# A two-layer diffusion trunk: softmax exponentials issued two steps ahead, decays behind a group's first step, and another order of the second layer's input projections

**Trace summary.** How to read it: one execution, slowest core, us unless ns; L and a number is a source line. 1 busy time by engine, 2 the same in 40 slices (tenths; PEclk the granted TensorE clock), 3 DMA queues, 4 the chain that set the end, 5 groups by cost and what they waited for, 6 DMA issues and landing times.

```text
span 2086.0 us, 50444 instructions
## 1 busy us (share of the span) xinstructions
PE 1741.6 (83%) x21836; PEld 1112.7 (53%) x21836; DVE 493.6 (24%) x959; ACT 312.3 (15%) x662; POOL 172.9 (8%) x300
## 2 busy tenths in 40 slices
PE   3799788978699998899988199878689997878993
PEld 1679455645466664466545188555456664444552
DVE  0444444544200000000000545555310000000002
ACT  1232311111000000000000233322100000000001
POOL 4300000000000000000000250000000000000000
PEclk9899778988799999999999599889789999999997
DMA  8742233482047999999995577236547999999995
GB/s 289 182 129 71 81 102 101 164 322 101 16 187 258 358 411 406 413 400 403 406 410 236 178 180 195 65 128 218 246 165 288 387 408 407 408 416 407 409 409 206
DMA packets 122951, 551.05 MB, mean 264 GB/s; under 512 B 18498, under 2 KB 46436, under 8 KB 73732
## 3 DMA queue, kind: packets, MB, share of 16 engines
q1 hardware_dynamic: 91092, 487.85, 59.7%
q0 software_dynamic: 17424, 49.67, 8.5%
q10 hardware_dynamic: 14368, 12.59, 2.0%
HBM read 520.98 MB, written 29.07 MB: 264 GB/s over the span
## 4 chain that ended last, share of the span: by engine, by line
PE 63%; DMA 23%; DVE 7%; ACT 3%; issue 2%; SPq 2%; ACTq 0%; POOL 0%; DVEq 0%; POOLq 0%
PE ps L1986 20%; DMA arena<-in_w_down 17%; PE ps L2001 11%; PE ps L1737 7%; PE ps L1907 4%; PE ps L1731 4%; PE ps L1807 3%; PE ps L1688 2%; PE ps L1775 2%; DMA dring<-in_w_mod 2%; PE ps L1966 2%; PE ps L1798 1%; DMA dring<-in_w_in 1%; PE ps L1843 1%; DMA arena<-in_w_gate 1%
## 5 line engine op out<-in xcount | busy, mean ns | idle before, releaser
L1986 PE MATMUL ps<-arena 128*32 128x256 f32 x11264 | 649.2, 387 | 61.4 <-DMA arena<-in_w_gate 37.8
L1986 PEld LDWEIGHTS ps<-arena 128*32 128x32 f32 x11264 | 359.6, 111 | 335.4 <-DMA arena<-in_w_gate 56.7
L2001 PE MATMUL ps<-arena 128*32 128x256 f32 x5632 | 331.5, 384 | 30.0 <-DMA arena<-in_w_down 24.1
L2001 PEld LDWEIGHTS ps<-arena 128*32 128x32 f32 x5632 | 179.3, 111 | 159.1 <-issue 41.7
L1651 DVE TENSOR_TENSOR arena<-arena,ps 128x256 f32<-128x256 f32 x88 | 33.2, 417 | 803.2 <-ACT arena L1047 803.1
L1047 ACT ACTIVATE arena<-ps 128x256 f32<-128x256 f32 x88 | 29.0, 381 | 559.8 <-PE ps L1986 559.8
L1737 PE MATMUL ps<-hT_hi,sub_hi 128*128 128x512 f32 (+2 forms) x240 | 88.9, 371 | 11.4 <-DVE sub_lo L1243 10.5
L1645 DVE COPY arena<-ps 128x512 f32<-128x512 f32 x46 | 31.8, 690 | 248.7 <-PE ps L1966 248.7
L819 POOL COPY idx<-idx 64x1 int32 x44 | 7.8, 177 | 987.6 <-PE ps L1966 987.6
L1243 DVE TENSOR_TENSOR sub_lo<-dring,sub_hi 128x768 fp32r<-128x768 f32 (+2 forms) x54 | 55.7, 1035 | 143.5 <-ACT sub_hi L889 143.5
L1737 PE MATMUL ps<-hT_hi,sub_lo 128*128 128x512 f32 (+2 forms) x240 | 88.0, 367 | 0.0
(11 more groups left out here) (249 smaller groups left out, 1765.4 us busy)
## 6 DMA issues: line engine op xcount, KB each, us to landing
arena<-in_w_gate SPq DMA_DIRECT2D x128, 1024.0 KB, 13.8
arena<-in_w_up SPq DMA_DIRECT2D x128, 1024.0 KB, 16.2
arena<-in_w_down SPq DMA_DIRECT2D x128, 1024.0 KB, 20.9
dring<-in_w_mod SPq DMA_DIRECT2D x48, 1024.0 KB, 5.5
dring<-in_w_in SPq DMA_DIRECT2D x12, 1536.0 KB, 9.6
yd<-arena ACTq DMA_DIRECT2D x176, 64.0 KB, 7.7
rows<-modd POOLq DMA_DIRECT2D x20, 512.0 KB, 5.8
dring<-in_w_out SPq DMA_DIRECT2D x4, 1536.0 KB, 7.4
```

Of the source, the lines that this page charges most:

```text
L1986: mm = pe.matmul(psum[j][32 * g:32 * g + 32, at:at + QW], xT3[:, kk, 32 * j:32 * j + 32], w[:, c * D + g * QW:c * D + (g + 1) * QW], start ...
L2001: mm = pe.matmul(psum[3 + j][32 * g:32 * g + 32, 0:QW], gT4[:, j, c, 32 * m:32 * m + 32], w[:, c * D + g * QW:c * D + (g + 1) * QW], start ...
```

**Starting point.**

| what | value |
|---|---|
| median of 3 runs (lowest, highest) | 2085.45 us (2084.2, 2091.57) |
| profiled execution, its own time | 2087.82 us |
| span of the profile | 2086.0 us |
| busy: PE, PEld, DVE, ACT, POOL | 1741.6, 1112.7, 493.6, 312.3, 172.9 us |
| mean granted TensorE clock | 0.914 of full |
| PE idle before the softmax transposes (L1787), ended by ACT L940 | 46.3 us |
| granted clock in 200:300, 300:400 (first layer), 1320:1360, 1360:1400 (second) | 0.76, 0.83, 0.83, 0.74 |
| PE busy in 1150:1180 and 1180:1200 | 3.05 and 5.05 us |
| a projection matmul of 256 columns, lower clock, then higher | 0.41 us, starts 0.21 apart; 0.28 us, starts 0.12 apart |

**Computes.**

```python
for l in range(DEPTH):                       # DEPTH = 2
    hx = rmsnorm(x, g_mix[l]) * (1 + mx[1]) + mx[0]          # latents
    hc = rmsnorm(xc, g_mix[l]) * (1 + mc[1]) + mc[0]         # context
    px, pc = split(hx @ w_in[l]), split(hc @ w_in[l])        # q k v gate a nq nk nv conv
    o_gc, st_f, st_b = gla_bidir(q_c, k_c, v_c, gf_c, gb_c, zero, zero)
    o_gx, _, _ = gla_bidir(q_x, k_x, v_x, gf_x, gb_x, st_f, st_b)
    o_nx = na_latent(nq_x, nk_x, nv_x, nk_c, nv_c, na_rpb[l])   # softmax
    o_cx = conv_module(px[8], conv_w[l], ...)                # a * sigmoid(gate), 31 taps
    x = x + mx[2] * (concat([gla_output(o_gx, ...), o_nx, o_cx]) @ w_out[l])
    # the context is mixed in the same way in the first layer only
    x = x + mx[5] * moe(h2x, ...)            # 16 experts, top 2 in a group
return rmsnorm(x, g_final)
```

**Change tried.** Three orders of work change. In the softmax, `na` issues the exponential of step n + 2 and not n + 1, and two are issued before the first decays; within a group the first softmax step now stands ahead of `decays` (ScalarE) and `differences` (VectorE) of the next group; in the tail ScalarE's share of the tail precedes the exponential. In the second layer the order of sub-blocks becomes cg, ca, a, q, k, and the cg and ca blocks, which need latents only there, are multiplied when tiles 0 and 1 are turned, with buffers of their own (`sub_first`, where `nk` and `nv` lie later); tiles 2 and 3 are turned behind the first ca block. The loads of c1, c0 and q/k in the second layer no longer wait for the gathers, and GpSimd's small loads (`small`) go ahead of the padding of the two weight buffers.

```diff
+        sub_first = [split_at(f"first{i}", arena_at + 4 * at, n) for i, (at, n) in enumerate((
+            (ends["nk"][0], KD * P), (ends["nk"][0] - 2 * KD * P, KD * P), (ends["nk"][0] + 2 * KD * P, KD * 2 * LR)))]
...
-        SUBS = [("q", 0, "qk"), ("q", 1, "qk"), ("k", 0, "qk"), ("k", 1, "qk"), ("cg", 0, "c1"), ("cg", 1, "c1"),
-                ("a", None, "c1"), ("ca", 0, "c0"), ("ca", 1, "c0")]
-        SUBS += [(nm, i, nm) for nm in ("v", "nq", "gate", "nk", "nv") for i in range(3 if nm in ("nq", "nk") else KD // 2)]
+        def subs(l):
+            conv_gate, conv_in = [[(nm, i, u) for i in range(2)] for nm, u in (("cg", "c1"), ("ca", "c0"))]
+            low, qk = [("a", None, "c1")], [(nm, i, "qk") for nm in "qk" for i in range(2)]
+            head = qk + conv_gate + low + conv_in if l == 0 else conv_gate + conv_in + low + qk
+            return head + [(nm, i, nm) for nm in ("v", "nq", "gate", "nk", "nv") for i in range(3 if nm in ("nq", "nk") else KD // 2)]
+
+        NSUB = len(subs(0))
+
+        ZHOOK = 7
+
+        def first_qk(l):
+            return 0 if l == 0 else 5
+
+        def sub_buffers(l, n):
+
+            if n >= first_qk(l):
+                return sub_ring[n % 2]
+            return sub_first[2 if n == 4 else n % 2]
+
+        def sub_reuses(l, n):
+
+            return None if n in (0, 1, 4, first_qk(l), first_qk(l) + 1) and not (l == 0 and n == 4) else n - 2
...
+            if meanwhile:
+                turned(0)
+                turned(1)
+                sumsq(2)
+                meanwhile(0)
+                sumsq(3)
+                deviation(1)
+                meanwhile(1)
+            elif len(tiles) > 2:
                 sumsq(2)
                 turned(0)
                 sumsq(3)
...
-                sp.wait_ge(*(past(f"comb{NT - 1}", l - 1) if l else past("rows_mix1", 0)))
-                dense_load(("in", l, "qk"), wide(w[:, C_QK:C_QK + UW]))
+                if l == 0:
+                    sp.wait_ge(*past("rows_mix1", 0))
+                    dense_load(("in", l, "qk"), wide(w[:, C_QK:C_QK + UW]))
...
                 dense_load(("in", l, "c1"), last_unit)
+                assert l == 0 or len(dunits) % ND == ND - 1
                 dense_load(("in", l, "c0"), wide(w[:, C_CONV:C_CONV + 256]))
+                if l:
+                    dense_load(("in", l, "qk"), wide(w[:, C_QK:C_QK + UW]))
...
+                pool.memset(cpad, 0.0).then_inc(*up("padded", l, 0))
                 if l:
-                    pool.wait_ge(*past("arena_free", l))
-                pool.memset(cpad, 0.0).then_inc(*up("padded", l, 0))
+                    small(l)
 
                 pool.wait_ge(*past("w_full", "ht", l, "mix", NT - 1, 1))
                 for parts in sub_ring:
                     for x in parts:
                         pool.memset(x[:, :].rearrange("p (k h d) -> p k h d", k=KD, h=2)[:, :, :, DK:DKP].bitcast(F32), 0.0
                                     ).then_inc(*up("padded", l, 1))
-                if l:
...
+                    if n == 0 or subs(l)[n - 1][2] != subs(l)[n][2]:
+                        act.wait_ge(*landed("in", l, subs(l)[n][2]))
+                    if sub_reuses(l, n) is not None:
+                        act.wait_ge(*past("w_full", *sub_key(l, sub_reuses(l, n))))
+                    if n - first_qk(l) in (0, 1):
                         act.wait_ge(*past("padded", l, 1))
...
-                sub_high(0)
-                sub_high(1)
-                for n, (nm, i, _) in enumerate(SUBS):
+                def conv_gate(i):
+
+                    w = streams_out(l)
+                    did(act.activation(ca4[:, i, 0:w, :], full("cg", l, i)[:, 0:w * SEQ].rearrange("p (s n) -> p s n", s=w),
+                                       ACT.Sigmoid), "w_act", "cg", l, i)
+
+                def first_subs(n):
+
+                    conv_gate(n)
+                    sub_high(n + 2)
+
+                if l == 0:
+                    norm_act(act, did, own, l, "mix", range(NT))
+                    sub_high(0)
+                    sub_high(1)
+                else:
+                    sub_high(0)
+                    sub_high(1)
+                    norm_act(act, did, own, l, "mix", range(NT), weigh(l - 1), first_subs)
+                for n, (nm, i, _) in enumerate(subs(l)):
+                    if l and n < 2:
+                        continue
                     sub_high(n + 2)
...
-                        if n + 1 < len(lst):
-                            na_exp(n + 1)
+                        if n + 2 < len(lst):
+                            na_exp(n + 2)
...
-                act.wait_ge(*past("w_full", *sub_key(l, len(SUBS) - 1)))
+                act.wait_ge(*past("w_full", *sub_key(l, NSUB - 1)))
                 act.wait_ge(*emptied("cc", l))
                 act.wait_ge(*emptied("ca", l, 0))
                 diagonals(0)
                 na_exp(0)
+                na_exp(1)
                 decays(0)
                 na(range(na_ahead(l)))
                 for n_g, (d, f) in enumerate(GROUPS):
                     did(act.copy(kit.rearrange("p (t n) -> p t n", t=NT),
                                  full("kt", l, d, f)[:, :].rearrange("p (t n) -> p t n", t=NT)), "w_act", "kt", l, d, f)
+                    na(na_steps(l, n_g, 0))
                     decays(n_g + 1)
-                    for stage in range(3):
-                        na(na_steps(l, n_g, stage))
+                    na(na_steps(l, n_g, 1))
+                    na(na_steps(l, n_g, 2))
 
...
                 for n_, parts in tail_steps(l):
-                    na([n_])
                     for part in parts:
                         tail(part)
+                    na([n_])
...
+                if meanwhile:
+                    turned(0)
+                    turned(1)
+                    ready(2)
+                    ready(3)
+                    meanwhile(0)
+                    stats(1)
+                    apply(2)
+                    apply(3)
+                    meanwhile(1)
+                elif len(tiles) > 2:
...
+                def conv_in(i):
+
+                    w = streams_out(l)
+                    b = full("ca", l, i)
+                    dve.wait_ge(*emptied("cg", l, i))
+                    dve.wait_ge(*past("padded", l, 0))
+                    did(dve.tensor_tensor(cp4[:, i, 0:w, HALF:HALF + SEQ],
+                                          b[:, 0:w * SEQ].rearrange("p (s n) -> p s n", s=w), ca4[:, i, 0:w, :], ALU.mult),
+                        "w_dve", "ca", l, i)
+
+                def first_subs(n):
+
+                    if n == 1:
+                        conv_in(0)
+                    sub_low(n + 2)
+
+                if l == 0:
+                    norm(l, "mix", range(NT), combine(l - 1))
+                    sub_low(0)
+                    sub_low(1)
+                else:
+                    sub_low(0)
+                    sub_low(1)
+                    norm(l, "mix", range(NT), combine(l - 1), first_subs)
+                for n, (nm, i, _) in enumerate(subs(l)):
+                    if l and n < 2:
+                        continue
...
+                    if nm == "ca" and (l, i) != (1, 0):
+                        conv_in(i)
+                    if n in (ZHOOK, ZHOOK + 1):
+                        for n_g in (2 * (n - ZHOOK), 2 * (n - ZHOOK) + 1):
+                            decay_argument(n_g)
...
                 for n_g, (d, f) in enumerate(GROUPS):
+                    na(na_steps(l, n_g, 0))
                     differences(n_g + 1)
-                    na(na_steps(l, n_g, 0))
...
+                lat, rest = range(NX), range(NX, NT)
+                for t in lat if l else range(NT):
+                    turn_rows(l, "mix", t)
+                turned_in(lat if l else range(NT))
+                for n, (nm, i, _) in enumerate(subs(l)):
                     sub_job(n)
-                    if nm == "ca":
-                        if i == 0:
+                    if (l, nm, i) == (1, "ca", 0):
+                        for t in rest:
+                            turn_rows(l, "mix", t)
+                    if (l, nm, i) == (1, "ca", 1):
+                        turned_in(rest)
+                    if n in (ZHOOK, ZHOOK + 1):
+                        if n == ZHOOK:
                             pe.wait_ge(*emptied("a", l))
                             pe.wait_ge(*past("small", l))
-                        for d, f in GROUPS[2 * i:2 * i + 2]:
```

More of the change, by code:

```diff
@@ L239, in build @@
         assert ends["states"][1] - ends["ST"][0] >= 2 * KD * P
+        sub_first = [split_at(f"first{i}", arena_at + 4 * at, n) for i, (at, n) in enumerate((
+            (ends["nk"][0], KD * P), (ends["nk"][0] - 2 * KD * P, KD * P), (ends["nk"][0] + 2 * KD * P, KD * 2 * LR)))]
+        assert ends["nk"][0] - 2 * KD * P >= 2 * KD * T and ends["nk"][0] + 2 * KD * P + 4 * KD * LR <= ends["nv"][1]
         xe = dring[:, ND - 1, KD * UW - D:]
@@ L311, in released @@
```

(66 more changed lines are left out.)

**After the run.** The kernel now needs 3.6% less time.

The changed kernel takes 2010.45 us (median; 2009.45 to 2015.72) against 2085.74 us: a ratio of 0.9639, 95% interval 0.9614 to 0.9664, 75 us faster. The forecast was 2041 us, between 2026 and 2062. The direction was right, and the size was too small by more than the range allowed.

A forecast was written before the change was run, and what follows sets the result against it. TensorE's own program was taken as the critical path where the change acts. Terms of 32 (softmax waits), 4 (clock) and 9 us (second layer's start) sum to 45 us, giving about 2041 us, between 2026 and 2062 us.

The forecast's parts named there:

- What bounds the kernel: Where the change acts, TensorE's own program is the critical path, so time saved there reaches the end.
- The idle time saved: Softmax transposes: 32 of TensorE's 46.3 us of waits for exponentials go; the rest returns as shorter waits.
- The clock term: Softmax: fewer gaps keep TensorE's clock, 0.74 to 0.83 there, higher; 4 us.
- All three terms of the sum: Softmax waits 32 us, higher clock 4 us, second layer's earlier start 9 us; 45 us together.
- The mechanism of the waits: Softmax: exponential queues behind next group's decays; issuing it a step earlier, with decays behind the first step, frees it.
- The named danger: Softmax: decays end too late in eight groups, 7 us each, 56 us of gaps; about 2086 us; slower had chance 0.02.
- The second layer's start: Second layer's first projections: four latent blocks done early, 12 us warm, less 2 to 4 us delay; 9 us.
- The delay: Second layer's start: work in between shifts context tiles slightly back, costing 2 to 4 us.

**Why the prediction was too small.**

**What bounds the kernel was right.** TensorE's program was said to be the critical path in the mixing stages, with what is saved there reaching the end. The first layer's stage became 47.1 us shorter, and its experts' stretch kept its length, 605.2 and 605.6 us.

**The idle time saved was undersized.** The prediction counted on 32 of 46.3 us of waits for exponentials, expecting the rest to come back as other waits. TensorE's idle time in the two mixing stages fell by 44.0 us: 44.5 of the 46.3 us went, and with them 5.4 us of waits for an exponential before the output products, which the prediction had not counted. Little came back, above all one wait of 2.1 us in the first layer and three of 1.0 us in the second.

**The clock term is the step that failed most.** All three terms of the sum were too small: 32, 4 and 9 us stood for 44.0, 22.7 and 16.5 us, and the clock makes 18.7 of the 38.2 us between the two sums. It was put at 4 us without a working; TensorE's busy time in the two mixing stages, for the same matmuls, fell by 22.7 us, as the granted clock rose from 0.79 to 0.90 in the first layer's stage and from 0.85 to 0.88 in the second's. That gaps cause this was tested: with the gaps of the kernel before filled by matmuls of zeros, and every exponential as late as before, the kernel took 2060.4 us, 27.6 us less, at clocks of 0.90 and 0.96; with fewer zeros, which left 1 to 4 us of each gap, it took 2078.1 us. What the rows of before could give is a bound. As an estimate, 184.1 us of matmuls at a clock of 0.79 and 105.8 us at 0.85 do the work of 184.1 × 0.79 + 105.8 × 0.85 = 235.4 us at full clock, so the clock could give back up to 54.5 us. How far it would rise was not known: with the 0.90 that the run showed the first stage works out at 184 × 0.79 / 0.90 = 162 us, and 163.4 us was measured. The prediction wrote down the low clock and took 4 of these 54.5 us by feel. Behind the longest gap of the kernel before, 9.64 us, the matmuls ran at 0.50 for 7.1 us:

```profile
248.94 1.12 PE L1787 MATMUL ps<-const,arena 128*128 128x128 f32 x4 [9.64 <-ACT arena L940]
```

```profile
248.90:256.00 7.10, 7.06 (x30) 3.64 (x31) 2.86 (x5) 1.64 (x5) 0.00 (x0) 0.50 0.00 0
```

The Trainium skill, TensorE: Matmul & The Clock Gate, "HAM oscillation — how this bites in real kernels", tells of a kernel whose waits between bursts of matmuls bring the lower clock after each wait, so that a gap is paid twice. The trace above agrees, and so do the stretches of some 6 us behind each of the second layer's three gaps of 6.0 to 6.1 us, all at 0.50.

**The mechanism of the waits was only half seen.** The prediction said that the exponential stands behind the decays and that both edits would free it. The two-steps-ahead order does it: with it and the tail order alone the kernel took 2025.3 us, as with all softmax orders. Decays and differences behind the first step, alone, made the kernel slightly slower, 2095.5 us (ratio 1.0036), since the waits moved to the linear attention's score blocks (up to 7.4 us in the first layer and 5.4 us in the second). What TensorE waits for is not the exponential of its own step but a bank of PSUM, the memory that its products go to. It takes three banks in turn, and this one still holds the block three back, scores that a later exponential has to empty. The program shows this, and the places of the waits agree in every run. The trace of before shows it too. The transposes that started at 1338.06 in the second layer belong to a step whose own exponential had ended at 1328.81; the one that ended their wait, at 1337.25, is the next step's:

```profile
1328.14 0.67 ACT L940 ACTIVATE arena<-ps,stat 128x512 f32<-128x512 f32 x1
```

**The named danger did not come.** The case for the other side was that the later decays come too late in each group, with 56 us of new gaps. With the exponentials left one step ahead gaps came at that place (21.9 us in the first layer), but what ended them was an exponential queued behind the decays, and not the decays. Issued two ahead, these exponentials stand before the decays, and the gaps are gone. A smaller cost was not foreseen: in the second layer the differences on VectorE, behind the first step, delay the states by some 2 us, TensorE waits 1.0 us in each of three groups, and the clock falls behind such a wait. With the differences left in front that stage took 104.0 us and not 117.2 us, and the kernel with the softmax orders alone 2014.3 us and not 2025.3 us. The whole change with the differences left in front was not run.

**The second layer's start was undersized too.** It was put at 9 us: four blocks of projections done early at the higher clock, 12 us, less a delay of 2 to 4 us. The stage, from the last expert matmul of the first layer, got 16.5 us shorter, and with this part alone the kernel was 12.6 us faster. The delay was as forecast: 56.9 - 54.1 = 2.8 us before the first block that needs all tiles. What follows took 97.4 us and not 116.7 us, a difference of 19.3 us. Four such blocks at 24 × 0.12 us are 11.5 us of that. The rest is read from the traces and not isolated by a run. The kernel before ran its first 3.6 us of projections at the lower clock and later stood 4.10 us behind a `w_in` block that landed late, with 3.4 us at the lower clock after that:

```profile
1201.50:1205.10 3.60, 3.55 (x17) 3.58 (x17) 0.77 (x1) 0.00 (x0) 3.60 (x8) 0.50 0.06 5
```

```profile
1280.77 1.99 ACT L889 CAST sub_hi<-dring 128x1024 fp32r<-128x1024 f32 x2 [6.35 <-DMA dring<-in_w_in]
```

```profile
1283.22 0.47 PE L1737 MATMUL ps<-hT_hi,sub_hi 128*128 128x512 f32 x1 [4.10 <-DVE sub_lo L1243]
```

After the change the `w_in` loads start at 1092.55, 12 us ahead of the last expert matmul, where they had started 21 us behind it; this wait is gone (1.0 us of waits in all is left in what follows), and the matmuls at the lower clock, 5.5 us at 0.50 from 1138.3 on, fall into time in which TensorE had stood still anyway.

**The main cause of the gain.** The exponential of a softmax step, issued one step earlier on ScalarE, frees a PSUM bank before TensorE asks for it. With this and the tail order alone TensorE stood idle 41.3 us less in the two mixing stages and, at a higher clock, was busy 24.7 us less, and the kernel took 2025.3 us against 2086.4 us; with the whole change the two are 44.0 and 22.7 us. The second layer's start adds 12.6 us by a run and 16.5 us by its stage.

**What to carry to other kernels.**

Price a gap of TensorE twice: its idle time, and the half-speed stretch behind it. The stage's busy time and granted clock bound the second part before any run (here 54.5 us at most; 4 us guessed, 22.7 us measured). When PSUM banks are taken in turn, look for the block that held the awaited bank, and issue what empties that one first; moving other work behind one such instruction can only hand the wait to the next, as it did here. Test each edit alone and read it by layer: the decays behind the first step gained 10.5 us in the first layer, and the differences behind it lost 13.2 us in the second.

**What the runs showed of the hardware.**

In the kernel with the softmax orders alone, a wait of TensorE of 1.00 us that ended at 1296.65, behind a run of 64 × 64 score blocks, was followed by 6.9 us at the lower clock (0.51), and the next such wait, which ended at 1318.85, by a stretch at 0.50 (6.4 us from 1318.9). With the same matmuls and no such wait the stage ran at 0.97. The length of the wait alone does not decide: a wait of 1.07 us in the same stage, behind blocks of 128 rows and ended at 1286.27, was followed by 9.3 us at 1.00. What the runs do not show is which part of the work ahead of a wait makes the difference. The Trainium skill, TensorE: Matmul & The Clock Gate, "A second HAM failure mode: psum-queue depth-cycling", tells of a kernel in which short idles between groups of matmuls, often repeated, made the clock swing between its two levels; the trace agrees for the waits behind the score blocks.

Matmuls of bf16 zeros, whose results nobody reads, put into gaps of 6 to 10 us, kept the clock up: 177 of them raised it from 0.79 to 0.90 in the first layer's stage and from 0.85 to 0.96 in the second's, and made the kernel 27.6 us faster.
